# S5 input factors turned by VectorE and by DMA through DRAM, in place of eight TensorE transposes per quarter

## What was changed

VectorE turns the 32x32 blocks of `Vt` inside each group of 32 partitions (`s5_blocks`). ScalarE's queue stores the result to DRAM (`keep_blocks`, 512 KB) and loads it back in four transfers which exchange the blocks (`load_blocks`, 128 KB each, in runs of 32 floats on both sides, 1,024 runs in each transfer). The products read `Vt` itself. `s5_turn` and the copies out of PSUM are gone. `load_turns` now stands ahead of `high_w` in ScalarE's stream. The whole diff but its file names:

```diff
@@ -144,6 +144,7 @@
     kd = nc.dram_tensor("s5_kernels", [4, 8, 16, 15 * 16], F, kind="Internal").ap()
     kept_e = nc.dram_tensor("s5_turns", [4, 128, 8 * (NCP + 1)], F, kind="Internal").ap()
     kept_v = nc.dram_tensor("s5_inputs", [4, 128, 1024], F, kind="Internal").ap()
+    kept_t = nc.dram_tensor("s5_blocks", [4, 128, 1024], F, kind="Internal").ap()
     kept_w = nc.dram_tensor("s5_outputs", [4, 128, 128 * (LC + 1)], F, kind="Internal").ap()
 
     top = ExitStack()
@@ -311,6 +312,7 @@
         T0 = xt_flat[:, 2728:2984].rearrange("p (t n) -> p t n", t=LC)
         u8s.append(s5buf("u8b", [128, 8, NC]))
         w_mid = s5buf("w_mid", [128, MID_SLOTS, 8, 128])
+        Vt_rows = Vt.rearrange("p r s t c -> p r s (t c)")
         Va = Vt[:, :, :, :, :].rearrange("p r s t c -> p r s (t c)")
         Vb = VT[:, :, :, :]
 
@@ -401,7 +403,8 @@
 
         su_out = [sem(f"su_out{n}") for n in range(4)]
         s5a, s5v, *bc_in = (sem(n) for n in ("s5a", "s5v", "b_in", "c_in"))
-        prep_done, turns_made, pairs_made, vt5_mm, vt5_ev, k5_mm, k5_ev = (sem(n) for n in ("prep_done", "turns_made", "pairs_made", "vt5_mm", "vt5_ev", "k5_mm", "k5_ev"))
+        prep_done, turns_made, pairs_made, blocks_made, k5_mm, k5_ev = (sem(n) for n in ("prep_done", "turns_made", "pairs_made", "blocks_made", "k5_mm", "k5_ev"))
+        blocks_out, blocks_in = sem("blocks_out"), sem("blocks_in")
         turns_out, pairs_out, turns_in, pairs_in, dd_in = (sem(n) for n in ("turns_out", "pairs_out", "turns_in", "pairs_in", "dd_in"))
         u8_in = [sem(f"u8_in{n}") for n in range(2)]
         kd_out, tz_in, x5_mm, xs5_done, fo_done, y5_mm, y5_turned, gelu_done = (sem(n) for n in ("kd_out", "tz_in", "x5_mm", "xs5_done", "fo_done", "y5_mm", "y5_turned", "gelu_done"))
@@ -899,26 +902,19 @@
                                   Wp[:, ri, st, 0:LC].rearrange("p j c -> p (j c)"), start=(ri == 0), stop=(ri == 1))
                 last.then_inc(k5_mm, 1)
 
-            def s5_turn(f):
-                pe.wait_ge(turns_in, 32 * f + 32)
+            def s5_inputs(f):
+                pe.wait_ge(blocks_in, 64 * f + 64)
                 if f:
                     pe.wait_ge(fo_done, f)
                 else:
                     pe.wait_ge(my_done, 2)
                     pe.wait_ge(ct_done, 6)
-                for ri in range(2):
-                    for st in range(4):
-                        last = tr(X[:, ri, 128 * st:128 * st + 128], Vt[:, ri, st].rearrange("p t c -> p (t c)"), ident[:, :])
-                last.then_inc(vt5_mm, 1)
-
-            def s5_inputs(f):
-                pe.wait_ge(vt5_ev, f + 1)
                 pe.wait_ge(u8_in[f % 2], 16 * LC * (f // 2 + 1))
                 for ri in range(2):
                     for st in range(4):
                         bank, c0 = (ri, NC * st) if st < 3 else (2, NC * ri)
                         for a in range(2):
-                            last = mm(X[head_rows(a), bank, c0:c0 + NC], VT[:, ri, st, head_rows(a)], u8s[f % 2][:, 2 * st + a], start=True, stop=True)
+                            last = mm(X[head_rows(a), bank, c0:c0 + NC], Vt_rows[:, ri, st, head_rows(a)], u8s[f % 2][:, 2 * st + a], start=True, stop=True)
                 last.then_inc(x5_mm, 1)
 
             def s5_outputs(f):
@@ -1088,8 +1084,6 @@
                 first, second = BESIDE[tile]
                 light(first)
                 light(second)
-                if name == "ak":
-                    s5_turn(i)
 
 
             light(("sz", 0))
@@ -1312,10 +1306,17 @@
                 act.dma_start(flat5(E5), kept_e[f]).then_inc(turns_in, 16)
                 act.dma_start(flat5(Vt), kept_v[f]).then_inc(turns_in, 16)
 
-            def s5_turned(f):
-                act.wait_ge(vt5_mm, f + 1)
-                fn(VT[:, 0].rearrange("p s n -> p (s n)"), X[:, 0], ACT.Copy)
-                fn(VT[:, 1].rearrange("p s n -> p (s n)"), X[:, 1], ACT.Copy).then_inc(vt5_ev, 1)
+            def keep_blocks(f):
+
+                act.wait_ge(blocks_made, f + 1)
+                act.dma_start(kept_t[f], VT[:, :, :, :].rearrange("p r s n -> p (r s n)")).then_inc(blocks_out, 16)
+
+            def load_blocks(f):
+
+                act.wait_ge(blocks_out, 16 * f + 16)
+                for i in range(4):
+                    act.dma_start(Vt_rows[:, :, :, 32 * i:32 * i + 32].rearrange("p r s c -> p (r s) c"),
+                                  kept_t[f][32 * i:32 * i + 32].rearrange("r (q j c) -> j r q c", q=8, j=4)).then_inc(blocks_in, 16)
 
             def load_u8(f):
 
@@ -1489,12 +1490,12 @@
             for n, tile in enumerate(WITH_BAND):
                 name, i = tile
                 after = WITH_BAND[n + 1] if n + 1 < len(WITH_BAND) else None
+                if name == "ak" and i > 0:
+                    load_turns(i)
                 if after:
                     high_w(after, 0)
                 if n:
                     store_heavy(WITH_BAND[n - 1])
-                if name == "ak" and i > 0:
-                    load_turns(i)
                 if tile == ("ak", 0):
                     act.wait_ge(turns_out, 128)
                 evac_heavy(tile)
@@ -1502,12 +1503,14 @@
                     act.dma_start(abias[:, :, :], bias_of(0)).then_inc(ab_in, 16)
                 if after:
                     high_w(after, 1)
+                if name == "ak":
+                    keep_blocks(i)
                 evac_light(BESIDE[tile][0])
+                if name == "ak":
+                    load_blocks(i)
                 if name == "ak" and i > 0:
                     s5_gelu(i - 1)
                 evac_light(BESIDE[tile][1])
-                if name == "ak":
-                    s5_turned(i)
 
             evac_light(("sz", 0))
             store_heavy(WITH_BAND[-1])
@@ -1912,9 +1915,18 @@
                     dve.wait_ge(gelu_done, f)
                 v.transpose(T0[:, :, :], X[:, 3, 0:256].rearrange("p (a t c) -> p t a c", a=2, t=LC)).then_inc(y5_turned, 1)
 
+            def s5_blocks(f):
+
+                dve.wait_ge(turns_in, 32 * f + 32)
+                if f:
+                    dve.wait_ge(fo_done, f)
+                v.transpose(VT[:, :, :, :].rearrange("p r s n -> p (r s n)"), Vt_rows.rearrange("p r s n -> p (r s n)")).then_inc(blocks_made, 1)
+
+            s5_blocks(0)
             for f in range(4):
                 s5_back(f)
                 if f < 3:
+                    s5_blocks(f + 1)
                     s5_outputs_turn(f)
 
 
```

## What the kernel has to compute

```python
bb_re = co_re[..., None] * B_re - co_im[..., None] * B_im
bb_im = co_re[..., None] * B_im + co_im[..., None] * B_re
bu_re = jnp.einsum('gpc,bsgc->bsgp', bb_re, ug)
bu_im = jnp.einsum('gpc,bsgc->bsgp', bb_im, ug)
...
_, _, x_re, x_im = lax.associative_scan(_ssm_combine, (a_re, a_im, bu_re, bu_im), axis=1)
```

## Baseline

| | before |
|---|---|
| median of 3 runs | 736.56 us |
| the profiled execution, its own time | 734.79 us |
| span of its slowest core (core 7) | 732.6 us |
| TensorE busy | 714.4 us (98%) |
| VectorE, ScalarE, GpSimd busy | 38%, 28%, 23% |
| granted TensorE clock, mean of each core | 0.993 to 0.998 |
| packets on the DMA queues, bytes | 49530, 133.38 MB |
| first transpose of f=0, last of f=3 | 439.9 us, 588.5 us |

### Its profile

The page is one execution under the profiler, slowest core; times in us unless marked ns, Lnnn a source line. Parts: engine busy times, 40 slices in busy tenths (PEclk is TensorE's granted clock), DMA queues, the critical chain, the costliest instruction groups (busy, mean ns, idle before and its releaser), DMA issues.

```text
span 732.6 us, 12544 instructions; the slowest of 8 cores (725.1 to 732.6 us)
## 1 busy us (share of the span) xinstructions
PE 714.4 (98%) x5366; PEld 689.2 (94%) x5366; DVE 280.2 (38%) x645; ACT 202.7 (28%) x362; POOL 170.5 (23%) x154
## 2 busy tenths in 40 slices
PE   7999999999999999999998999999999999999995
PEld 6889899999999999999998899999999998889995
DVE  4730482007841997750022104306107033333312
ACT  4776622122120112110012311122122202533223
POOL 1001372221223313312100231353252424000011
PEclk9999999999999999999999999999999999999999
DMA  8999533444416347482099924777695568999451
GB/s 236 314 300 289 165 112 88 144 104 113 144 58 161 97 144 175 127 225 97 3 259 288 265 86 149 208 172 194 235 214 177 192 173 234 291 331 328 126 202 64
DMA packets 49530, 133.38 MB, mean 182 GB/s; under 512 B 9220, under 2 KB 18052, under 8 KB 48932
## 3 DMA queue, kind: packets, MB, share of 16 engines
q1 hardware_dynamic: 37108, 112.63, 52.3%
q10 hardware_dynamic: 12368, 19.96, 8.9%
HBM read 118.95 MB, written 15.66 MB: 184 GB/s over the span
## 4 chain that ended last, share of the span: by engine, by line
PE 83%; DMA 10%; SPq 4%; ACT 2%; issue 1%; DVE 1%; DVEq 0%
PE G L707 20%; PE G L724 16%; PE G L726 15%; PE G L725 15%; PE G L1118 7%; DMA xt<-x_tok 5%; DMA w_mid<-w_all 3%; DMA xs<-x_tok 2%; SPq L487 2%; SPq L481 1%; PE X L921 1%; PE X L837 1%; PE G L1133 1%; PE X L1031 1%; PE X L983 1%
## 5 line engine op out<-in xcount | busy, mean ns | idle before, releaser
L724 PE MATMUL G<-xhi,wparts 128*128 128x400 f32 (+2 forms) x832 | 268.7, 323 | 1.2 <-ACT su_ev L1235 1.2
L726 PE MATMUL G<-xhi,wparts 128*128 128x400 f32 (+2 forms) x832 | 265.3, 319 | 0.0
L725 PE MATMUL G<-xlo,wparts 128*128 128x400 f32 (+2 forms) x832 | 265.2, 319 | 0.0
L724 PEld LDWEIGHTS G<-xhi,wparts 128*128 128x128 f32 x832 | 157.3, 189 | 6.7 <-issue 1.7
L725 PEld LDWEIGHTS G<-xlo,wparts 128*128 128x128 f32 x832 | 157.3, 189 | 0.0
L726 PEld LDWEIGHTS G<-xhi,wparts 128*128 128x128 f32 x832 | 157.0, 189 | 0.0
L625 POOL TENSOR_TENSOR wparts<-wr,wparts 128x1024 fp32r<-128x1024 f32 x34 | 83.7, 2460 | 244.0 <-ACT wparts L1207 244.0
L707 PE MATMUL G<-xs,wr 128*128 128x144 f32 (+1 forms) x928 | 119.0, 286 | 1.2 <-DMA wr<-w_all 1.2
L707 PEld LDWEIGHTS G<-xs,wr 128*128 128x128 f32 x928 | 116.5, 189 | 2.3 <-DMA wr<-w_all 1.5
L1207 ACT ACTIVATE wparts<-wr 128x1024 fp32r<-128x1024 f32 x37 | 39.1, 1057 | 141.5 <-PE G L726 135.7
L707 PE MATMUL G<-xs,w_mid 128*128 128x144 f32 x320 | 40.9, 285 | 0.0
(11 more groups left out here) (393 smaller groups left out, 809.9 us busy)
## 6 DMA issues: line engine op xcount, KB each, us to landing
wr<-w_all SPq DMA_DIRECT2D x107, 512.0 KB, 6.5
w_mid<-w_all SPq DMA_DIRECT2D x28, 512.0 KB, 8.8
w_late<-w_all SPq DMA_DIRECT2D x16, 512.0 KB, 10.1
xt<-x_tok SPq DMA_DIRECT2D x9, 512.0 KB, 11.6
xraw<-x SPq DMA_DIRECT2D x4, 800.0 KB, 21.7
xraw<-x SPq DMA_DIRECT2D x8, 384.0 KB, 10.8
xs<-x_tok SPq DMA_DIRECT2D x5, 512.0 KB, 12.6
abias<-bias_p ACTq DMA_DIRECT2D x4, 640.0 KB, 10.6
```

What stands on the lines that cost most here:

```text
L724: mm(o, whi[:, kh, k % 8], xhi[r][:, k], start=(k == 0), stop=False)
L725: mm(o, whi[:, kh, k % 8], xlo[r][:, k], start=False, stop=False)
L726: return mm(o, wlo[:, kh, k % 8], xhi[r][:, k], start=False, stop=(k == KT - 1))
```

## Measured

The edit cost 7.3% of the run time.

The changed kernel takes 791.2 us, the median of its six runs, beside 736.5 us for the kernel before in the same session. The ratio is 1.0731, with a 95% interval from 1.0701 to 1.0760. That is 52 to 56 us more, and outside the range of the prediction. The span of core 7, the core of the rows of before, went from 732.6 to 783.9 us, 51.3 us more.

The account below looks back on a forecast made before the run. The prediction took TensorE to bound the kernel where the change acts: 30 us of waits for the blocks over four rounds, less 3.6 us of transposes, is 26 us more, so 762 us, with a range of 734 to 790 us.

Parts of the forecast that it names:

- TensorE bounds the stage: Where the change acts, TensorE is busy without a gap, so only its own stream or its waits move the end.
- eight transposes a quarter are worth 3.6 us in all: Eight transposes per quarter leave TensorE's stream; a quarter gives back 0.9 us and four give back 3.6 us.
- VectorE's turn and ScalarE's side lie beside the path: The two copies of ScalarE and the turn on VectorE were claimed to lie beside TensorE's path; no size given.
- the loads go out directly behind the first light tile: Light tile read at 485.5 us, loads out at about 486.5, products at 496.5 without the transposes: 10 us left.
- the landing: Blocks land 15 to 20 us after issue; TensorE waits 4 to 11 us a round, say 7.5, together 30 us.
- The price of a run: 33 to 71 ns per 128-byte run, from input-load packets of about 460 bytes; 256 runs per engine, 8.4 to 18 us.
- The sharing: Weights and the input loads share the 16 engines with the four block loads while these move; no separate size given.
- The rows that were taken for the landing: Profile rows in which eight loads with 0.4 MB took 8.7 and 15.7 us to land.
- The way to the other side: 128-byte runs cost clearly less than the packets, loads land within 10 us, only transposes count: 733 us; chance of faster 0.2.

## Looking back

### Why the prediction was wrong

The cause of the 54 us, shown by runs: the four loads that exchange the blocks are 4,096 runs of 128 bytes a quarter, and they landed 20 to 24 us after the first issue where TensorE could spare 11, because SyncE's loads of weights and output factors moved at the same time. With those loads held until the blocks were in, and all else as changed, the kernel took 749.4 us in place of 790.2 (1.018 and 1.073 times the kernel before). With the same bytes in rows of 4 KB, which leaves out the exchange, it took 733.2 us and waited 0.3 us.

- That TensorE bounds the stage, and that eight transposes a quarter are worth 3.6 us in all, was right. With everything of the change in place but the short runs and the exchange that they make, the kernel took 733.2 us beside 737.0 before, a ratio of 0.9943, which is 2.4 to 6.0 us.
- That VectorE's turn and ScalarE's side lie beside the path was right for the work. VectorE's turn of a quarter took 1.25 us, and no wait of TensorE names it.
- That the loads go out directly behind the first light tile, about 10 us ahead of the products, was right, with 11 us measured: 496.8 us, and the products were reached at 507.9 us.
- The step that failed is the landing, forecast "15 to 20 us after issue" with "4 to 11 us" of waiting a round, 30 us in sum. In core 7 the landing came after 20.4 us in the first round and 23 to 24 us in the other three, and the waits were 9 to 13 us, 46.8 us in all. The price of a run was taken as 33 to 71 ns of an engine's busy time, from packets of some 460 bytes. It was 13 ns (34.6% of 32 engine-us over 851 runs), but the pace did not go by it: even alone the runs moved at 851 in 2 us over 16 engines, one in 38 ns for each engine, 9.6 us a quarter. The sharing was counted as one added price, and that was wrong. While SyncE's loads moved, 943 of the second round's 4,096 runs moved in 14 us, and from 507 to 509 us only 53, a sixteenth of their own rate. In the first three rounds the landing came 1 to 2.3 us after the end of SyncE's loads plus the time of the remainder at the rate of the runs alone. The rows that were taken for the landing (8.7 and 15.7 us) are medians for one load of 65 KB each from its own issue, not for a group of loads.
- A term was missing, and it took the time out of the range: the clock. Waits of 46.8 us less 3.6 us of transposes would have given about 780 us. Behind the waits of 9 to 13 us the granted clock stood at 0.50, 1.2 GHz, for 3.1, 5.2, 3.7 and 5.7 us of work, and the 32 input products took 3.5 to 3.7 us in place of 1.95. Half of these 17.7 us, some 9 us, is an estimate of the loss. With filler products that kept TensorE busy through most of the waits the kernel took 780.6 us, 7 to 10 us less. The Trainium skill, "TensorE: Matmul & The Clock Gate", section "What's actually happening", has the engine at 1.2 GHz when idle and at 2.4 GHz after sustained activity; the trace agrees, with 0.50 up to 461 us, while the engine had been idle and then first worked, and 0.99 behind it.
- The way to the other side, that short runs cost clearly less, came true of the engines' busy time (13 ns a run), but not of the landing.

The sum for core 7, whose span went from 732.6 to 783.9 us: 46.8 us of waits less 3.6 us of transposes is 43.2 us; the other 8.1 of its 51.3 us answer to the 7 to 10 us of clock.

The Trainium skill, "DMA: Bandwidth & Descriptors", section "Queues, rings and completion order", says that each DMA engine takes turns between the queues it has work for, one packet at a time, and that such a packet typically holds 9 to 17 descriptors. The rows show both queues moving side by side, but no single turn, and the counts of runs were not in one proportion: 53 beside 217 of SyncE's from 507 to 509 us, 322 beside 171 from 503 to 505 us. In the kernel with rows of 4 KB, with both queues together at 97 to 103% of the engines, ScalarE's passed 49 to 60 packets in 2 us, of 2.4 to 2.9 KB on average. So about the same number of packets in 2 us carried 0.12 to 0.16 MB there and 0.01 MB in short runs. Why they came to be so few was not measured.

Open: by which resource SyncE's loads hold the short runs back. Their count stayed at 54 in 2 us from 509 to 511 us, when the engines were busy for 47% of the time, so the engines' busy time alone does not explain it. Open, too: why the short runs do not exceed 851 in 2 us when the engines are busy for only a third of the time. The issue of one load of 1,024 runs took 2.4 us with the queue alone, which is the same pace as that of the transfers; this fits a limit in making the descriptors as well as a queue that is full, and no run isolates either. Nor does any run tell how much of the delay is owed to the weights and how much to the output factors, which were held together.

### What to carry to other kernels

Price a transfer of many short runs by its own rate in runs and then by what is on the other queue at that moment: here its landing was the end of the heavy traffic plus the remainder, and 1 to 2 us more, and not its bytes over a bandwidth. A layout change that saves a busy engine 0.9 us a round must land inside the gap between the issue and the first use; here the same bytes in long rows did so and the short runs did not. When TensorE, never idle before, gets a wait of 10 us, add the work done at half clock behind it: here 3 to 6 us of work a wait, some 2 us lost.

### What the runs showed of the hardware that was not expected

- Runs of 128 bytes moved alone at 838 to 851 in 2 us (53 to 54 GB/s) in the changed kernel and in the one with SyncE's loads held, and runs of 256 bytes at 569 in 2 us (72 GB/s), both with the 16 engines busy for only about a third.
- The issue of the short runs holds the issuing engine: four issues took 19.28 us, in which ScalarE did nothing else (0.45 us is the median of one with rows of 4 KB, and 8.33 us of four short ones with SyncE's loads held). Here the delayed reading of PSUM did not reach TensorE, whose only waits in this stage are those for the blocks and 0.3 us for weights; that it would cost more in a kernel with less room is an argument and was not run.
- In stretches in which both queues together filled the engines, ScalarE's passed 53 packets of 128 bytes in 2 us in the changed kernel, and 49 to 60 of 2.4 to 2.9 KB on average with long rows. It was not always so few: 322 to 353 short ones passed in 2 us from 501 to 505 us.
- The granted clock stayed at 0.50 for 3.1 to 5.7 us of work behind waits of 9 to 13 us, and not equally long behind each.
